# Splitting the RMSNorm of layer 0 into three steps that run one tile apart

## The chip, the cores and the metric

The kernel runs on the eight cores of one Trainium2 chip, each with its share of the tokens (1024 context tokens and 2432 latent tokens with their halo). No core waits for another. The metric is the device time of the slowest core, in microseconds; lower is better.

## The reference, cut to what matters

Two groups of tokens (context `x_prompt`, latent `x_sample`) pass through two layers. Each layer is one modulated pre-norm block with a gated residual. Only the head of layer 0 matters here:

```python
def rms_norm(x, g):
    y = x * rsqrt(mean(x * x, axis=-1) + 1e-6)
    return y * g

def ada_modulate(x, cond, norm_g, w_ada, b_ada):
    shift, scale, gate = split(silu(cond) @ w_ada + b_ada, 3)
    return rms_norm(x, norm_g) * (1 + scale) + shift, gate

h, gate = ada_modulate(y, cond, norm_g, w_ada, b_ada)       # 1024 features a token
a, b, ga, q, k, v, gb = split(h @ w_in, SPLITS_EVEN)         # 1024 x 3584
...                                                          # conv, attention, w_out, then layer 1
```

## The kernel before, in words

A small scheduler class records every operation in program order for five in-order queues (PE, ACT, DVE, POOL, SP) and derives the waits from named buffers. Two of its rules matter. An operation that reads a PSUM buffer counts as a writer of it (`Buf(..., excl=True)`, the lines with `excl_reads`), so two readers of one PSUM bank on different engines wait for each other in program order. And a DMA queue is in order as well: an SP transfer that must wait for its buffer holds up every SP transfer recorded after it.

Layer 0 has a first stage (`stA`, the subject here), a barrier, and then convolution, attention and output projection; layer 1 follows behind another barrier. `stA` is a generator that handles a supertile: four tiles of 128 tokens (the last one three). There are seven: two of context, five of latents. `run_streams` runs two at a time and calls each once in a round up to its next `yield`; both started together and have equally many steps, so supertiles 0 and 1 go in lockstep, then 2 and 3, then 4 and 5, and 6 runs alone. Below they are pair 1, pair 2, pair 3 and the single one, and s0 and s1 are the two streams of a pair. A third generator, `modgen`, gets one step at the end of each round. It prepares the other modulation vectors in pieces of three steps: a DMA issue on SP, a cast of the weights (by turns on DVE and ACT), and a group of matmuls, for "g" pieces (pieces 0 to 7 and 24 to 31) 16 of them followed by two DVE adds into `G`.

A supertile begins with the norm of its tiles (`norm_to_hT`), one tile a step:

1. ACT: `Square` of the tile `Xt` with a row sum, then `Ln` and `Exp` of the 128 sums, which give the reciprocal root `rs` (the statistics).
2. DVE: `xn = Xt * rs` in bf16 (the scaling).
3. PE: eight 128x128 transposes, four into PSUM bank `PSB[0]` and four into `PSB[1]`.
4. The evacuation with modulation into `hT`: four ACT instructions read bank 0, four DVE instructions read bank 1.

Behind step 4 the tile two further on is loaded into the same one of two `X` buffers of its stream (`xload`, SP). After the last tile a supertile issues the loads of the first two tiles of its successor, then come the products with `W0` (`fm_group`, `tm_group`), which need the whole `hT`. Q, K, V and gates go out to HBM by POOL at the end of the supertile.

Engines and lines in the profile are those of the helpers: L279 is any ACT instruction, L287 the DVE scaling, L289 the DVE evacuation, L303 a matmul, L311 a transpose, L268 a DMA issue.

Of the kernel before, what the change touches and what calls it, by code (L numbers as in the profile page):

```python
# [8 lines left out]
ALU = mybir.AluOpType  # L9
AF = mybir.ActivationFunctionType  # L10
# [144 lines left out]
def build_program():  # L155
# [40 lines left out]
    with ExitStack() as es:  # L196
# [12 lines left out]
        PRM = es.enter_context(nc.sbuf_tensor("PRM", [128, 80], F32))  # L209
# [4 lines left out]
        PSB = [es.enter_context(nc.psum_tensor(f"psb{i}", [128, 1024], BF16)) for i in range(2)]  # L214
        bPSF = [Buf(f"psf{i}", True) for i in range(6)]
        bPSB = [Buf(f"psb{i}", True) for i in range(2)]
# [4 lines left out]
        bSM, bG, bMOD, bAM, bIDB, bBDB, bON, bSC, bPRM = (Buf(n) for n in  # L221
                                                             ["SM", "G", "MOD", "AM", "IDB", "BDB", "ON", "SC", "PRM"])
# [4 lines left out]
        def stat():  # L227
            s_ = st_ctr[0] % 8
            st_ctr[0] += 1
            return ST[:, 8 * s_:8 * s_ + 8], stat_bufs[s_]  # L230
# [36 lines left out]
        def dma(q, out, in_, reads=(), writes=()):  # L267
            return S.add(q, lambda e: e.dma_start(out=out, in_=in_), reads, writes, dma=True)  # L268

        def act(out, in_, func, reads, writes, bias=None, scale=None, accum=None):  # L270
            def fn(e):
                kw = {}
                if bias is not None:
                    kw["bias"] = bias
                if scale is not None:
                    kw["scale"] = scale
                if accum is not None:
                    kw["accum_out"] = accum
                return e.activation(out=out, in_=in_, func=func, **kw)  # L279
            return S.add("act", fn, reads, writes)  # L280
# [4 lines left out]
        def tsc(out, in0, s1, s2, op0, op1, reads, writes, eng="dve"):  # L285
            if s2 is None:
                return S.add(eng, lambda e: e.tensor_scalar(out=out, in0=in0, scalar1=s1, scalar2=None, op0=op0),  # L287
                             reads, writes)
            return S.add(eng, lambda e: e.tensor_scalar(out=out, in0=in0, scalar1=s1, scalar2=s2, op0=op0, op1=op1),  # L289
                         reads, writes)  # L290
# [16 lines left out]
        def transposes(lst, reads, writes):  # L307
            def fn(e):
                ins = None
                for (o, i) in lst:  # L310
                    ins = e.transpose(out=o, in_=i, identity=IDB[:])  # L311
                return ins
            return S.add("pe", fn, list(reads) + [bIDB], writes)
# [25 lines left out]
        bMODl = [Buf("MOD0"), Buf("MOD1")]  # L339
        bAMl = [Buf("AM0"), Buf("AM1")]  # L340
# [79 lines left out]
        def Asc(l, ci, k):  # L420
            return AM[:, l * 2 + ci, k:k + 1]

        def Bsc(l, ci, k):
            return MOD[:, l, 2 * k + ci:2 * k + ci + 1]
# [3 lines left out]
        def norm_to_hT(Xt, bX, xn, bxn, junk, bjunk, hT_dst, bhT, l, ci, evac_act=False, rs_pre=None):  # L428
            if rs_pre is not None:
                rs, bs = rs_pre  # L430
            else:
                st_, bs = stat()
                ss, rs = st_[:, 0:1], st_[:, 1:2]
                act(junk, Xt, AF.Square, [bX], [bjunk, bs], accum=ss)
                act(rs, ss, AF.Ln, [bs, bPRM], [bs], bias=PRM[:, 0:1], scale=1.0 / 1024)
                act(rs, rs, AF.Exp, [bs], [bs], scale=-0.5)
            tsc(xn, Xt, rs, None, ALU.mult, None, [bX, bs], [bxn])
            for hf in range(2):
                pb, bpb = PSB[hf], bPSB[hf]
                transposes([(pb[:, j * 128:(j + 1) * 128], xn[:, (hf * 4 + j) * 128:(hf * 4 + j + 1) * 128])  # L440
                            for j in range(4)], [bxn], [bpb])
            for j in range(4):
                for hf in range(2):
                    k = hf * 4 + j
                    pb, bpb = PSB[hf], bPSB[hf]
                    if hf == 0:
                        act(hT_dst[:, k, :], pb[:, j * 128:(j + 1) * 128], AF.Identity, [bpb, bAMl[l], bMODl[l]], [bhT[0]],
                            scale=Asc(l, ci, k), bias=Bsc(l, ci, k))
                    else:
                        tsc(hT_dst[:, k, :], pb[:, j * 128:(j + 1) * 128], Asc(l, ci, k), Bsc(l, ci, k), ALU.mult, ALU.add,  # L450
                            [bpb, bAMl[l], bMODl[l]], [bhT[1]])

        def run_streams(gens, width, stagger=0, bgen=None):
            active = []
            it = iter(gens)
            if stagger:
                g0 = next(it, None)
                if g0 is not None:
                    active.append(g0)
                    for _ in range(stagger):  # L460
                        try:
                            next(g0)
                        except StopIteration:
                            active.remove(g0)
                            break
            while True:
                while len(active) < width:
                    g = next(it, None)
                    if g is None:
                        break  # L470
                    active.append(g)
                if not active:
                    break
                for g in list(active):
                    try:
                        next(g)
                    except StopIteration:
                        active.remove(g)
                if bgen is not None:
                    try:  # L480
                        next(bgen)
                    except StopIteration:
                        bgen = None
            if bgen is not None:
                for _ in bgen:
                    pass
# [4 lines left out]
        X_ = [cf.get(f"X{i}", [1024]) for i in range(4)]  # L491
# [5 lines left out]
        JUNK, bJUNK = cb.get("junk", [1024])  # L497
        XN = [cb.get(f"xn{i}", [1024]) for i in range(2)]
# [27 lines left out]
        def stA(sti, ci, tiles):  # L526
            sl = sti % 2
            nt = len(tiles)
            N = nt * 128
            hT, bhT0 = HT[sl]  # L530
            bhT = HTB[sl]
# [6 lines left out]
            def xload(sti_, jj_):  # L538
                ci_, tiles_ = supertiles[sti_]
                tg_ = tiles_[jj_]  # L540
                Xt_, bX_ = X_[(sti_ % 2) * 2 + jj_ % 2]
                src = xp[tg_ * 128:(tg_ + 1) * 128, :] if ci_ == 0 else xs[(tg_ - 8) * 128:(tg_ - 7) * 128, :]
                dma("sp", Xt_, src, writes=[bX_])
                xloaded.add((sti_, jj_))

            for jj in range(min(2, nt)):
                if (sti, jj) not in xloaded:
                    xload(sti, jj)
            for jj, tg in enumerate(tiles):
                Xt, bX = X_[sl * 2 + jj % 2]  # L550
                xn, bxn = XN[sl]
                norm_to_hT(Xt, bX, xn, bxn, JUNK, Buf("j"), hT[:, :, jj * 128:(jj + 1) * 128], bhT, 0, ci)
                if jj + 2 < nt:
                    xload(sti, jj + 2)
                yield
            if sti + 2 < len(supertiles):
                for jj in range(min(2, len(supertiles[sti + 2][1]))):
# [55 lines left out]
            if ci == 0:  # L613
                for jj, tg in enumerate(tiles):
# [7 lines left out]
                    kss, bs = stat()  # L622
# [16 lines left out]
            else:  # L639
# [10 lines left out]
            yield  # L650

        run_streams((stA(sti, ci, tiles) for sti, (ci, tiles) in enumerate(supertiles)), 2, stagger=0,
                    bgen=modgen(WFq, BGq))
        psf_n[0] = 4
# [306 lines left out]
        if PHASES_DONE >= 3:  # L961
# [10 lines left out]
            JUNK, bJUNK = cb.get("junk", [1024])  # L972
# [5 lines left out]
            XN = [cb.get(f"xn{q}", [1024]) for q in range(NSTR)]  # L978
# [279 lines left out]
```

How the kernel before makes its waits and increments, by code:

```python
            def f(eng):  # L113
                waited = {}
                for idx, op in enumerate(self.ops[e]):
                    for d in sorted(op["deps"], key=str):
                        if d[0] == "op":
                            key = ("op", d[1])
                            val = count[d[1]][d[2]]
                            sem = sems[d[1]]
                        else:
                            key = ("dma", d[1])
                            val = d[2]
                            sem = dma_sems[d[1]]
                        if waited.get(key, 0) >= val:
                            continue
                        eng.wait_ge(sem, val)
                        waited[key] = val
                    if op["fn"] is None:
                        continue
                    ins = op["fn"](eng)
                    if op["dma"]:
                        ins.then_inc(dma_sems[op["ref"][1]], 16)
                    elif idx in count[e]:
                        ins.then_inc(sems[e], 1)
```

## Time and profile before

| | us |
|---|---|
| median of three runs | 2036.97 (2034.07 to 2037.1) |
| the profiled execution | 2037.87 |
| its span on the slowest core, core 3 | 2036.3 |
| spans of all eight cores | 2015.6 to 2036.3 |
| first stage (`stA`), core 3 | about 91 to 691 |
| busy over the span: PE, DVE, ACT | 1371.5 (67%), 786.2 (39%), 724.3 (36%) |

Times in the rows below count from the start of the span of core 3. The busy shares are means over stages of different kind, and the stage touched here has two sorts of stretches that alternate: the norms, where PE does little but transposes, and the products, where it is busy nearly throughout.

### The profile page before, as it was taken

The numbers are of one execution on the slowest core, as the hardware profiler recorded it, in microseconds if no ns is written. First come the engines' busy times: TensorE is split into PE (matmuls) and PEld (weight loads), VectorE is DVE, ScalarE is ACT, GpSimd is POOL, SyncE is SP. The second block draws the span as 40 slices with busy tenths as digits, with TensorE's granted clock in tenths as the row PEclk, the third lists the DMA queues.
The fourth block names the chain that finished last, engine by engine and source line by source line (L and its number), as shares of the span: only waits on it lengthen the run. The fifth ranks groups of instructions, "written<-read, shape, count | busy, mean of one in ns | idle before, by whom it ended". The sixth has DMA issues, their size and how long they took to land.

```text
span 2036.3 us, 30370 instructions; the slowest of 8 cores (2015.6 to 2036.3 us)
## 1 busy us (share of the span) xinstructions
PE 1371.5 (67%) x10272; PEld 790.4 (39%) x10272; DVE 786.2 (39%) x1471; ACT 724.3 (36%) x1382; POOL 97.0 (5%) x154
## 2 busy tenths in 40 slices
PE   0039855974986376237686786876864888878876
PEld 0024322432433164113244343443632656555643
DVE  1034353433323412332524325243342465655564
ACT  1152554275263212223355454554542212121210
POOL 0000020010001100000000000000000000000000
PEclk9999976996997798558786896877665889898887
DMA  9541246235103511241310403104047321111110
GB/s 233 113 131 57 83 133 180 63 105 152 45 11 120 108 20 52 84 150 63 115 43 18 150 1 125 43 1 151 2 129 152 72 84 53 73 53 53 42 63 32
DMA packets 101272, 170.93 MB, mean 84 GB/s; under 512 B 11056, under 2 KB 67840, under 8 KB 100992
## 3 DMA queue, kind: packets, MB, share of 16 engines
q1 hardware_dynamic: 74832, 91.57, 14.5%
q0 software_dynamic: 26288, 77.41, 14.3%
q8 instruction: 85, 1.39, 0.3%
q14 instruction: 67, 0.55, 0.1%
HBM read 136.06 MB, written 51.32 MB: 92 GB/s over the span
## 4 chain that ended last, share of the span: by engine, by line
PE 49%; ACT 15%; DMA 14%; DVE 12%; issue 9%; ACTq 0%; DVEq 0%; POOL 0%; SPq 0%; POOLq 0%
PE psf L303 47%; ACT WKB L279 8%; DMA ZB<-w_in 5%; ACT WK L279 4%; DVE WK L283 3%; DMA WK<-xs 3%; DVE WKB L293 2%; PE psb L311 2%; DMA WK<-ebias 2%; DVE WKB L287 2%; DVE WKB L283 1%; ACT L279 1%; DMA ZB<-cvv 1%; ACT ST L279 1%; DMA WK<-xp 1%
## 5 line engine op out<-in xcount | busy, mean ns | idle before, releaser
L303 PE MATMUL psf<-WKB,ZB 128*128 128x128 bf16 (+4 forms) x4764 | 636.8, 289 | 132.2 <-ACT WKB L279 47.7
L303 PE MATMUL psf<-ZB,WKB 128*128 128x512 bf16 (+3 forms) x2856 | 513.0, 336 | 109.7 <-DVE WKB L297 43.4
L303 PEld LDWEIGHTS psf<-WKB,ZB 128*128 128x128 bf16 (+1 forms) x4764 | 372.7, 101 | 346.7 <-issue 181.8
L279 ACT ACTIVATE WKB<-psf 128x512 bf16<-128x512 f32 (+3 forms) x587 | 288.3, 505 | 433.2 <-PE psf L303 300.2
L303 PEld LDWEIGHTS psf<-ZB,WKB 128*128 128x128 bf16 x2856 | 247.7, 109 | 335.2 <-issue 178.4
L303 PE MATMUL psf<-WKB 128*128 128x65 bf16 (+1 forms) x1584 | 165.2, 241 | 114.6 <-ACT WKB L279 99.4
L311 PE MATMUL psb<-IDB,WKB 128*128 128x128 bf16 x516 | 60.9, 284 | 260.8 <-DVE WKB L287 241.8
L303 PEld LDWEIGHTS psf<-WKB 128*128 128x128 bf16 (+1 forms) x1584 | 98.7, 110 | 200.0 <-issue 183.2
L279 ACT ACTIVATE WKB<-psb,MOD,AM 128x128 bf16<-128x128 bf16 x208 | 95.6, 459 | 207.2 <-PE psb L311 192.3
L283 DVE TENSOR_TENSOR WKB<-WKB,ZB 128x640 bf16<-128x640 bf16 (+1 forms) x136 | 65.9, 485 | 254.7 <-ACT WKB L279 254.7
L311 PEld LDWEIGHTS psb<-IDB,WKB 128*128 128x128 bf16 x516 | 44.8, 127 | 275.6 <-issue 275.6
L279 ACT ACTIVATE WK<-WK 128x512 f32<-128x512 f32 (+4 forms) x96 | 77.7, 809 | 176.0 <-DVE WK L283 121.5
L279 ACT ACTIVATE WK<-psf 128x512 f32<-128x512 f32 (+1 forms) x91 | 53.4, 586 | 171.5 <-PE psf L303 164.3
L283 DVE TENSOR_TENSOR WK<-WK 128x512 f32<-128x512 f32 (+2 forms) x136 | 103.4, 761 | 26.5 <-DMA WK<-xs 13.9
L289 DVE TENSOR_SCALAR WKB<-psb,AM,MOD 128x128 bf16<-128x128 bf16 x208 | 71.6, 344 | 81.8 <-PE psb L311 64.1
L297 DVE CAST WKB<-psf 128x512 bf16<-128x512 f32 x100 | 68.4, 689 | 83.5 <-PE psf L303 83.0
L283 DVE TENSOR_TENSOR WK<-psf,G 128x512 f32<-128x512 f32 x98 | 67.6, 690 | 71.7 <-PE psf L303 63.1
L279 ACT ACTIVATE WKB<-WK 128x1024 bf16<-128x1024 f32 (+3 forms) x57 | 51.9, 910 | 118.5 <-DMA WK<-w_ada 48.4
L293 DVE SCALAR_TENSOR_TENSOR WKB<-WK,psf 128x512 bf16<-128x512 f32 (+1 forms) x59 | 39.5, 670 | 104.4 <-ACT WK L279 104.4
L293 DVE SCALAR_TENSOR_TENSOR WKB<-psf,PRM,WKB 128x128 bf16<-128x128 f32 x192 | 66.5, 349 | 17.6 <-DVE WKB L293 1.9
L279 ACT ACTIVATE WK<-psf,SM 128x512 f32<-128x512 f32 (+1 forms) x56 | 35.9, 641 | 89.3 <-PE psf L303 51.3
L279 ACT ACT_TABLE_LOAD x35 | 44.9, 1283 | 37.6 <-PE psf L303 21.3
(81 smaller groups left out, 667.9 us busy)
## 6 DMA issues: line engine op xcount, KB each, us to landing
WK<-xs SPq DMA_DIRECT2D x36, 512.0 KB, 6.2
WK<-w_ada SPq DMA_DIRECT2D x32, 512.0 KB, 3.9
sY<-WK POOLq DMA_DIRECT2D x25, 512.0 KB, 3.6
WK<-sY SPq DMA_DIRECT2D x25, 512.0 KB, 4.1
WK<-w_ada SPq DMA_DIRECT2D x4, 2048.0 KB, 21.0
WK<-xp SPq DMA_DIRECT2D x16, 512.0 KB, 4.4
ys<-WK POOLq DMA_DIRECT2D x16, 512.0 KB, 2.9
ZB<-w_in POOLq DMA_DIRECT2D x8, 896.0 KB, 9.8
```

Source lines behind the costliest of these rows:

```text
L279: return e.activation(out=out, in_=in_, func=func, **kw)
L283: return S.add(eng, lambda e: e.tensor_tensor(out=out, in0=in0, in1=in1, op=op), reads, writes)
L287: return S.add(eng, lambda e: e.tensor_scalar(out=out, in0=in0, scalar1=s1, scalar2=None, op0=op0), reads, writes)
L289: return S.add(eng, lambda e: e.tensor_scalar(out=out, in0=in0, scalar1=s1, scalar2=s2, op0=op0, op1=op1), reads, writes)
L293: return S.add(eng, lambda e: e.scalar_tensor_tensor(out=out, in0=in0, scalar=scalar, in1=in1, op0=op0, op1=op1), reads, writes)
L297: return S.add(eng, lambda e: e.tensor_copy(out=out, in_=in_), reads, writes)
L303: ins = e.matmul(o, lhsT=l, rhs=r, start=st, stop=sp)
L311: ins = e.transpose(out=o, in_=i, identity=IDB[:])
```

## The change

`norm_to_hT` stays for layer 1. For layer 0 it is split into `norm_stats` (item 1 of the list above), `norm_xnT` (items 2 and 3) and `norm_evac` (item 4), and the loop over the tiles becomes a loop of `nt + 2` steps. Step `stp` evacuates tile `stp - 2`, scales and transposes tile `stp - 1`, issues the load of tile `stp + 1`, and takes the statistics of tile `stp`, in that order. The eight transposes of a tile now go to one bank, `PSB[sl]`, where `sl` is the stream's number, and its eight evacuation instructions alternate between ACT (even `k`) and DVE (odd `k`) on that bank.

```diff
--- before.py
+++ after.py
@@ -450,6 +450,29 @@
                         tsc(hT_dst[:, k, :], pb[:, j * 128:(j + 1) * 128], Asc(l, ci, k), Bsc(l, ci, k), ALU.mult, ALU.add,
                             [bpb, bAMl[l], bMODl[l]], [bhT[1]])
 
+        def norm_stats(Xt, bX, junk):
+            st_, bs = stat()
+            ss, rs = st_[:, 0:1], st_[:, 1:2]
+            act(junk, Xt, AF.Square, [bX], [Buf("j"), bs], accum=ss)
+            act(rs, ss, AF.Ln, [bs, bPRM], [bs], bias=PRM[:, 0:1], scale=1.0 / 1024)
+            act(rs, rs, AF.Exp, [bs], [bs], scale=-0.5)
+            return rs, bs
+
+        def norm_xnT(Xt, bX, xn, bxn, rs, bs, bank):
+            tsc(xn, Xt, rs, None, ALU.mult, None, [bX, bs], [bxn])
+            pb, bpb = PSB[bank], bPSB[bank]
+            transposes([(pb[:, k * 128:(k + 1) * 128], xn[:, k * 128:(k + 1) * 128]) for k in range(8)], [bxn], [bpb])
+
+        def norm_evac(hT_dst, bhT, l, ci, bank):
+            pb, bpb = PSB[bank], bPSB[bank]
+            for k in range(8):
+                if k % 2 == 0:
+                    act(hT_dst[:, k, :], pb[:, k * 128:(k + 1) * 128], AF.Identity, [bpb, bAMl[l], bMODl[l]], [bhT[0]],
+                        scale=Asc(l, ci, k), bias=Bsc(l, ci, k))
+                else:
+                    tsc(hT_dst[:, k, :], pb[:, k * 128:(k + 1) * 128], Asc(l, ci, k), Bsc(l, ci, k), ALU.mult, ALU.add,
+                        [bpb, bAMl[l], bMODl[l]], [bhT[1]])
+
         def run_streams(gens, width, stagger=0, bgen=None):
             active = []
             it = iter(gens)
@@ -546,12 +569,19 @@
             for jj in range(min(2, nt)):
                 if (sti, jj) not in xloaded:
                     xload(sti, jj)
-            for jj, tg in enumerate(tiles):
-                Xt, bX = X_[sl * 2 + jj % 2]
-                xn, bxn = XN[sl]
-                norm_to_hT(Xt, bX, xn, bxn, JUNK, Buf("j"), hT[:, :, jj * 128:(jj + 1) * 128], bhT, 0, ci)
-                if jj + 2 < nt:
-                    xload(sti, jj + 2)
+            rsd = {}
+            for stp in range(nt + 2):
+                if 0 <= stp - 2 < nt:
+                    j2 = stp - 2
+                    norm_evac(hT[:, :, j2 * 128:(j2 + 1) * 128], bhT, 0, ci, sl)
+                if 0 <= stp - 1 < nt:
+                    j1 = stp - 1
+                    Xt, bX = X_[sl * 2 + j1 % 2]
+                    norm_xnT(Xt, bX, XN[sl][0], XN[sl][1], *rsd[j1], sl)
+                    if j1 + 2 < nt:
+                        xload(sti, j1 + 2)
+                if stp < nt:
+                    rsd[stp] = norm_stats(X_[sl * 2 + stp % 2][0], X_[sl * 2 + stp % 2][1], JUNK)
                 yield
             if sti + 2 < len(supertiles):
                 for jj in range(min(2, len(supertiles[sti + 2][1]))):
```

## Rows read from the trace of the kernel before

**Rows 1.** Busy time by stretch: us, busy and count by engine, PE clock, DMA share, GB/s.
```profile
94.93:141.24 46.31, 8.10 (x66) 6.47 (x67) 16.46 (x37) 27.00 (x62) 6.02 (x8) 1.00 0.44 135
290.35:333.15 42.80, 8.29 (x79) 6.84 (x79) 16.95 (x38) 25.57 (x62) 12.01 (x15) 0.50 0.91 240
333.15:450.17 117.02, 106.95 (x560) 47.87 (x556) 39.48 (x62) 52.38 (x84) 3.03 (x5) 0.98 0.25 75
450.17:493.75 43.58, 11.46 (x97) 9.59 (x97) 17.33 (x41) 25.37 (x62) 6.22 (x8) 0.50 0.78 208
611.54:630.85 19.31, 3.04 (x25) 2.36 (x26) 7.46 (x16) 10.33 (x25) 6.80 (x9) 0.53 0.87 273
```

**Rows 2.** Timeline of one tile in pair 3: start, us, engine, operation, idle before.
```profile
456.68 1.05 ACT L279 ACTIVATE WKB<-WK 128x1024 bf16<-128x1024 f32 x1
458.30 0.20 ACT L279 ACTIVATE ST<-ST 128x1 f32<-128x1 f32 x1
458.61 0.75 DVE L287 TENSOR_SCALAR WKB<-WK,ST 128x1024 bf16<-128x1024 f32 x1 [1.80 <-ACT ST L279]
459.51 1.01 PE L311 MATMUL psb<-IDB,WKB 128*128 128x128 bf16 x8 [4.51 <-DVE WKB L287]
460.19 2.12 ACT L279 ACTIVATE WKB<-psb,MOD,AM 128x128 bf16<-128x128 bf16 x4 [1.69 <-PE psb L311]
460.63 1.70 DVE L289 TENSOR_SCALAR WKB<-psb,AM,MOD 128x128 bf16<-128x128 bf16 x4 [1.27 <-PE psb L311]
462.20 1.05 ACT L279 ACTIVATE WKB<-WK 128x1024 bf16<-128x1024 f32 x1
```

**Rows 3.** The tile view of the transpose banks: count, duration ns min/median/max.
```profile
L279 ACT ACTIVATE WKB<-psb,MOD,AM x208: 455/460/462, 99.7 to 1996.9; 128x128 bf16<-128x128 bf16 x104
L289 DVE TENSOR_SCALAR WKB<-psb,AM,MOD x208: 342/344/347, 100.2 to 1996.8; 128x128 bf16<-128x128 bf16 x104
```

**Rows 4.** Timeline: one hand-over from ACT to DVE, one from DVE to ACT.
```profile
641.76 0.49 ACT L279 ACTIVATE WK<-psf 128x384 f32<-128x384 f32 x1 [2.11 <-PE psf L303]
642.49 0.55 DVE L293 SCALAR_TENSOR_TENSOR WKB<-WK,psf 128x384 bf16<-128x384 f32 x1 [2.04 <-ACT WK L279]
...
270.22 0.68 DVE L623 TENSOR_REDUCE ST<-WK 128x8 f32<-128x512 f32 x1
270.99 0.30 ACT L279 ACTIVATE ST<-ST,PRM 128x8 f32<-128x8 f32 x1 [1.79 <-DVE ST L623]
```

**Rows 5.** Timeline at the start of pair 1, with the SP queue (SPq).
```profile
91.02 0.81 SPq L268 DMA_DIRECT2D WK<-xp  x2
94.93 1.06 ACT L279 ACTIVATE WKB<-WK 128x1024 bf16<-128x1024 f32 x1 [34.21 <-DMA WK<-xp]
96.16 1.28 ACT L279 ACT_TABLE_LOAD   x1
98.98 1.27 SPq L268 DMA_DIRECT2D WK<-xp  x3
104.03 1.06 ACT L279 ACTIVATE WKB<-WK 128x1024 bf16<-128x1024 f32 x1 [2.17 <-DMA WK<-xp]
```

**Rows 6.** DMA view, issues from 300 to 306 and 452 to 455: count, KB, us to landing.
```profile
WK<-xs SPq DMA_DIRECT2D x1, 512.0 KB, 12.1
...
WK<-xs SPq DMA_DIRECT2D x1, 512.0 KB, 13.8
```

**Rows 7.** Timeline: the scaling and the load that the two transfers of rows 6 follow.
```profile
303.61 0.75 DVE L287 TENSOR_SCALAR WKB<-WK,ST 128x1024 bf16<-128x1024 f32 x1 [2.08 <-ACT ST L279]
...
453.92 5.85 SPq L268 DMA_DIRECT2D WK<-xs  x2
```

**Rows 8.** Timeline of pair 3: the matmuls and the adds of a "g" piece.
```profile
471.37 1.91 PE L303 MATMUL psf<-ZB 128*128 128x128 bf16 x16
473.38 0.69 DVE L283 TENSOR_TENSOR G<-psf,WK 128x128 f32<-128x128 f32 x2
```

**Rows 9.** Timeline of the single supertile: load, transposes, a late statistic, first product.
```profile
614.62 0.33 SPq L268 DMA_DIRECT2D WK<-xs  x1
614.68 1.01 PE L311 MATMUL psb<-IDB,WKB 128*128 128x128 bf16 x8 [5.13 <-DVE WKB L287]
624.92 1.06 ACT L279 ACTIVATE WKB<-WK 128x1024 bf16<-128x1024 f32 x1 [1.91 <-DMA WK<-xs]
630.85 18.62 PE L303 MATMUL psf<-WKB,ZB 128*128 128x384 bf16 x96 [2.07 <-DVE WKB L289]
```

## The prediction, written before the changed kernel was run

> **What bounds the kernel now.** I looked first at the spans and clocks of the cores (all eight alike, so core 3 stands for them), then at the page's 40 slices, which show PE going idle three times in the first stage, then at the busy time by stretch, cut at the first `Square` and at the first product of each pair [rows 1]. The reader is to see there that the norm of a pair takes 42.8 to 46.3 us, in which PE works 8 to 11 us and ACT, the busiest, 25 to 27; in the products between them PE works 107 of 117 us. So time saved in a norm stretch comes off the end one for one: nothing else is under way, and the barrier behind the stage passes it on. The four norm stretches are 152 us together, the only place that the change can touch.
>
> What sets the pace inside one is in the timeline [rows 2]. From one `Square` to the next it is 5.52 us: statistics 1.82 (456.68 to 458.50), scaling, transposes, then the two evacuations side by side, 2.12 on ACT over 1.70 on DVE. The next tile's `Square` stands behind the evacuation in ACT's queue, so eight tiles are one serial chain. ACT idles 1.69 us a tile, while scaling and transposes run. This idle time, 13.5 us a pair, is what the new order can fill.
>
> **The change part by part.**
>
> *The evacuation.* Today ACT reads one bank and DVE the other. Now both read the same bank in turns, and since a PSUM read counts as a write in the scheduler, each of the eight instructions waits for the one before it on the other engine. Four take 0.46 and four 0.344 us [rows 3]. The hand-overs: ACT to DVE took 0.11 (458.50 to 458.61, [rows 2]) and 0.24 (642.25 to 642.49, [rows 4]), DVE to ACT 0.09 (270.90 to 270.99, [rows 4]). I take 0.17 and 0.12. From the first ACT instruction to the last of DVE that is 4 x 0.46 + 4 x 0.344 + 4 x 0.17 + 3 x 0.12 = 4.26 us, where it was 2.12. ACT is held for 3.64 of them (it leaves after its fourth; the next instruction starts 0.1 before that ends, as in [rows 2]). Bounds: with 0.11 and 0.09 everywhere the evacuation takes 3.9, with 0.24 everywhere 4.9.
>
> A rule of the Trainium skill speaks to this edit. The trace shows ACT and DVE reading two banks at once, 2.12 us over 1.70 [rows 2]. The page "PSUM — Partial Sum Buffer", section "PSUM bank collisions raise a hardware error", says that two engines must not touch the same bank and the same 32 partitions together, two readers included, and have to be kept apart by semaphores. By it the alternation can't be relaxed, and the parallel form needs two banks a tile; the trace of before agrees as far as it goes, for it holds no such overlap on one bank.
>
> *The steady step.* ACT now has evacuation and statistics of a tile with no gap for PE: 3.64 + 1.82 = 5.46 us against 5.52. What is filled is lost again to the hand-overs. DVE (evacuation, then 0.75 for the scaling) keeps pace, with 1 us to spare a step.
>
> *A pair without stalls.* Steps 0 and 1 have no evacuation: 4 x 1.82 = 7.3. Steps 2 and 3: 4 x 5.46 = 21.8, together 29.1. Steps 4 and 5 have no statistics under which scaling could hide. The evacuation s0(2) takes 4.26; DVE then scales s0(3), 0.85 with its wait, before its first instruction of s1(2), of which ACT's has run, so 4.26 - 0.63 = 3.63 remain; 0.85 and 0.1 for s1(3) in the same way, 3.63 for s0(3), 0.15 until PE: 29.1 + 13.5 = 42.6. The last evacuation, s1(3), hides under the products of s0, as it does today. Before: 42.80 and 43.58 [rows 1].
>
> *Two more rounds a pair for `modgen`.* The norm rounds of three pairs hold 18 of its steps instead of 12. Counting rounds (three to a piece, 43 rounds now in pair 1, 39 in pair 2), the matmuls of a "g" piece fall into step 3 of pair 1 and of pair 3. Its DVE adds wait in DVE's queue for the transposes of s1 (1.01) and the 16 matmuls (1.91) [rows 2, 8], behind them stands the evacuation of s0(2). The adds end 3.65 after the last statistics, DVE is wanted 0.63 after them: 3.0 us lost in pair 1 and in pair 3. Today this lies under ACT's evacuation. An ACT cast lands in pair 2 in exchange for one right before it: nothing. In return the product stretches, which PE fills, lose one "g" group and one small group of matmuls: -2.2.
>
> *The loads.* An `X` buffer was loaded two steps ahead of its use, with its reload issued behind the scaling; now the scaling comes one step later, so only one round remains.
> - Pair 1 gains at the start. Today s1's first load stands in SP's queue behind the reload of s0's first buffer, which waits for the scaling: issued from 98.98, used at 104.03 [rows 5]. In the new order all four first loads go out at 91.0 to 92.7; at the spacing seen (5.05 from issue to use) s1's tile is there by about 97, before ACT has finished s0's statistics with its table load, 94.93 + 1.82 + 1.28 = 98.0 [rows 5]. So step 2 begins at 98.0 + 3 x 1.82 = 103.5, the first product at 103.5 + 35.3 + 3.0 = 141.8, against 141.24 now: +0.6.
> - Pair 2: the reload of s0's second buffer leaves 12.5 after the first `Square`, at 302.9. The nearest transfer left at 304.4 (behind the scaling of [rows 7]) and took 12.1 us [rows 6], for the stores of the pair before fill the DMA engines (share 0.91 [rows 1]). Landing 314.9 to 316.5; wanted at 290.35 + 7.3 + 5.46 + 5.46 + 3.64 = 312.2. I take a stall of 2.8 (bounds 0 and 4.3). 42.6 + 2.8 - 42.8 = +2.6.
> - Pair 3: the reload of s0's first buffer leaves at 453.92 as today [rows 7] and lands 13.8 later, 467.7 [rows 6]; it is wanted at 450.17 + 7.3 + 3.64 = 461.1. Today it is wanted a whole round later. Stall 6.7 (bounds 0 and 7.5); the later ones find more time. 42.6 + 6.7 + 3.0 - 43.6 = +8.7.
> - The single supertile has no partner to fill ACT. Counted from 611.54: statistics twice, 3.6; evacuation of tile 0 behind the transposes (615.69, [rows 9]), 4.25 to 8.5; tile 2 lands at 13.4, as today (624.92), and its statistics, to 15.2, stand in ACT's queue before the evacuation of tile 1, which so ends at 19.4; scaling, transposes, evacuation of tile 2: 0.85 + 1.2 + 4.3, first product at 25.9. It was 19.31 [rows 1]: +6.6. Were the load on time, it would be +4.
>
> **Sum.** +0.6 + 2.6 + 8.7 + 6.6 - 2.2 = +16.3 on the profiled execution, 2037.87, so 2054.2; that execution is 0.9 above the median of the runs, hence 2053.3. Nothing behind the barrier changes, so all of it reaches the end.
>
> **Rivals.**
> - *The pipeline pays (faster).* Place: the hand-overs. Price if the alternation were not serial, so that ACT needs 2.02 a tile: pair 1 -12, pair 2 -6 and pair 3 -3 (both then wait 7 to 8 us for a reload), single +1, about 2016. It decides from the point where an evacuation holds ACT for less than 3.6. For it: ACT's 1.69 us of idle time a tile. Against: the buffer rule, and durations that hardly vary [rows 3]. Hand-overs at their lower bound alone, 27 evacuations at 0.36 less, only bring 2053 down to 2044.
> - *A wash.* Reloads land in time, since the next supertile's four loads now leave after the norm and not during it, and hand-overs cost less. Without stalls the sum is 0.6 - 0.2 + 2 + 4 - 2.2 = 4, less 0 to 10: 2031 to 2041, and up to 2044 with a little stall; middle 2037. Against: the transfers in question left before those four loads do, and took 12 to 14 us nonetheless.
> - *Dearer hand-overs.* With 0.2 to 0.24 on both sides an evacuation costs 0.4 to 0.6 more, 27 of them 11 to 17 us: 2066. For it: the one hand-over behind an ACT read of PSUM in [rows 4] is the 0.24.
>
> **How the numbers follow.** Forecast (2044 to 2062) 0.60; dearer hand-overs 0.15; a wash 0.14; the pipeline pays 0.11. Under 0.2% (4 us) a measurement tells nothing: faster means under 2032.9, slower over 2041.0. Faster: 0.11 and a little of the wash, 0.13. Same: most of the wash, 0.11. Slower: the rest, 0.76. The range runs from the middle of the wash to dear hand-overs: 2037 to 2067.
>
> **What the profile after would show.** Right: the evacuation as single ACT and DVE instructions in turns, about 4.3 us a tile, never overlapping; one tile a 5.4 to 5.5 us; in pair 3 ACT waiting 6 to 7 us for a load of `xs` before its fifth `Square`; in pair 1 s1's first `Square` at 98, not 104; an idle DVE of 3 us before the "g" adds of pair 1 and 3; 25 to 26 us in the single one. Wrong: ACT and DVE busy at once on a bank; norm stretches under 40 us; no wait of ACT for a load in pair 3; or a difference that lies behind 690 us.

## The result, and the profile after

The changed kernel is slower. Over 10 runs each its median is 2046.13 us, that of the kernel before 2037.03; the ratio is 1.0053 with a 95% interval of 1.0039 to 1.0067, which is 8 to 14 us, 10.8 in the middle. The forecast was 16.3 us slower, range 2037 to 2067. (Some runs of either kernel fell in a slower state of the chip; the ratio leaves them out.)

Busy time by stretch, first `Square` of a pair to its first product, and the products of pair 2. The columns are those of [rows 1], core 3 again.

```profile
95.76:139.88 44.12, 9.81 (x81) 7.94 (x82) 16.45 (x40) 26.07 (x62) 6.11 (x8) 1.00 0.56 165
287.76:331.31 43.55, 8.83 (x88) 7.27 (x89) 16.60 (x39) 25.82 (x63) 11.64 (x15) 0.50 0.89 264
331.31:451.85 120.54, 109.43 (x576) 49.76 (x576) 40.38 (x66) 52.39 (x83) 2.96 (x4) 0.98 0.24 72
451.85:501.76 49.91, 11.12 (x96) 9.17 (x97) 17.57 (x45) 24.88 (x62) 6.60 (x9) 0.51 0.64 183
618.97:641.45 22.48, 3.04 (x25) 2.36 (x26) 6.96 (x16) 10.20 (x25) 7.20 (x9) 0.52 0.71 234
```

Pair 1 fell from 46.31 to 44.12 us, pair 2 rose from 42.80 to 43.55, pair 3 from 43.58 to 49.91, the single supertile from 19.31 to 22.48. ACT's busy time in each is as before within 1 us: nothing was added to its work, only waits. The third row is a surprise: the products of pair 2, whose code no edit touches, took 120.54 us instead of 117.02.

One of these comparisons starts from a wrong place. The first stretch of [rows 1] ends at 141.24, and that is not the first product of pair 1: it is the end of the last transposes (140.23 + 1.01). Behind them the kernel before runs the matmuls of a "g" piece, and the first product starts 1.5 us later, as its timeline shows:

```profile
141.03 1.91 PE L303 MATMUL psf<-ZB 128*128 128x128 bf16 x16
142.74 1.49 PE L303 MATMUL psf<-WKB,ZB 128*128 128x512 bf16 x3
```

From first `Square` to first product the norm of pair 1 took 47.81 us before, so it fell by 3.7 and not by 2.2; the products behind it were 1.5 shorter before than that cut makes them.

The timeline of one tile, pair 1, stream s1, answers to [rows 2] and [rows 3].

```profile
109.15 0.44 ACT L279 ACTIVATE WKB<-psb,MOD,AM 128x128 bf16<-128x128 bf16 x1
109.69 0.34 DVE L289 TENSOR_SCALAR WKB<-psb,AM,MOD 128x128 bf16<-128x128 bf16 x1 [0.99 <-ACT WKB L279]
110.14 0.46 ACT L279 ACTIVATE WKB<-psb,MOD,AM 128x128 bf16<-128x128 bf16 x1 [0.55 <-DVE WKB L289]
110.77 0.34 DVE L289 TENSOR_SCALAR WKB<-psb,AM,MOD 128x128 bf16<-128x128 bf16 x1 [0.73 <-ACT WKB L279]
111.21 0.46 ACT L279 ACTIVATE WKB<-psb,MOD,AM 128x128 bf16<-128x128 bf16 x1 [0.61 <-DVE WKB L289]
...
112.64 1.04 ACT L279 ACTIVATE WKB<-WK 128x1024 bf16<-128x1024 f32 x1
112.91 0.34 DVE L289 TENSOR_SCALAR WKB<-psb,AM,MOD 128x128 bf16<-128x128 bf16 x1 [0.73 <-ACT WKB L279]
...
114.36 0.44 ACT L279 ACTIVATE WKB<-psb,MOD,AM 128x128 bf16<-128x128 bf16 x1
```

ACT and DVE take turns and never overlap on a tile. The evacuation takes 4.10 us (109.15 to 113.25) where it took 2.12, a hand-over 0.17 from ACT to DVE (110.60 to 110.77) and 0.10 back (111.11 to 111.21). From one evacuation to the next it is 5.21 us: the pipeline does fill ACT, but mostly with waiting for DVE.

The start of pair 1, against [rows 5]; the "g" piece behind step 3 of pair 1; the reloads in pairs 2 and 3, against [rows 6, 7]; and the single supertile, against [rows 9], all from the timeline:

```profile
95.76 1.06 ACT L279 ACTIVATE WKB<-WK 128x1024 bf16<-128x1024 f32 x1 [41.39 <-DMA WK<-xp]
98.78 1.04 ACT L279 ACTIVATE WKB<-WK 128x1024 bf16<-128x1024 f32 x1
100.50 1.04 ACT L279 ACTIVATE WKB<-WK 128x1024 bf16<-128x1024 f32 x1
...
125.29 1.91 PE L303 MATMUL psf<-ZB 128*128 128x128 bf16 x16
127.31 0.69 DVE L283 TENSOR_TENSOR G<-psf,WK 128x128 f32<-128x128 f32 x2 [2.97 <-PE psf L303]
128.34 0.46 ACT L279 ACTIVATE WKB<-psb,MOD,AM 128x128 bf16<-128x128 bf16 x1 [3.12 <-DVE WKB L289]
...
310.63 1.06 ACT L279 ACTIVATE WKB<-WK 128x1024 bf16<-128x1024 f32 x1 [1.49 <-DMA WK<-xs]
...
455.48 1.96 SPq L268 DMA_DIRECT2D WK<-xs  x2
469.09 1.06 ACT L279 ACTIVATE WKB<-WK 128x1024 bf16<-128x1024 f32 x1 [6.78 <-DMA WK<-xs]
...
621.73 0.33 SPq L268 DMA_DIRECT2D WK<-xs  x1
629.28 1.06 ACT L279 ACTIVATE WKB<-WK 128x1024 bf16<-128x1024 f32 x1 [2.15 <-DMA WK<-xs]
641.45 8.84 PE L303 MATMUL psf<-WKB,ZB 128*128 128x384 bf16 x36 [4.44 <-DVE WKB L289]
```

The reader is to see four things. The second `Square` of pair 1 starts right behind s0's statistics instead of 9.1 us after the first. DVE idles 2.97 us before the adds of a "g" piece, and ACT waits 3.12 us before its second evacuation instruction, where it waits about 0.6 otherwise. In pair 3 ACT waits 6.78 us for a tile whose load left at 455.48. In the single supertile the same kind of wait is 2.15, for a load that landed 7.5 us after its issue; the forecast had taken 10.2.

### The profile page after: what moved, and what is told of

The parts are those of the page before. It is cut to its first block, busy times and chain, and to the rows that moved or that the text cites. A ratio compares the mean times of both kernels' runs of the same rounds, so it can differ in the third digit from the quotient of the medians.

```text
span 2043.5 us, 30510 instructions; the slowest of 8 cores (2022.7 to 2043.5 us)
## 1 busy us (share of the span) xinstructions
PE 1371.7 (67%) x10272; PEld 788.3 (39%) x10272; DVE 783.7 (38%) x1471; ACT 721.0 (35%) x1382; POOL 99.2 (5%) x154
## 4 chain that ended last, share of the span: by engine, by line
PE 49%; ACT 14%; DMA 14%; DVE 12%; issue 9%; DVEq 1%; ACTq 0%; POOL 0%; SPq 0%; POOLq 0%
PE psf L303 48%; ACT WKB L279 8%; DMA ZB<-w_in 5%; ACT WK L279 4%; DVE WK L283 3%; DMA WK<-xs 3%; DVE WKB L293 2%; DMA WK<-ebias 2%; DVE WKB L283 1%; ACT L279 1%; DVE WKB L289 1%; PE psb L311 1%; DVE WKB L287 1%; DMA sY<-WK 1%; DMA ZB<-w_out 1%
## 5 line engine op out<-in xcount | busy, mean ns | idle before, releaser
L293 DVE SCALAR_TENSOR_TENSOR WKB<-psf,PRM,WK 128x512 bf16<-128x512 f32 (+1 forms) x32 | 23.0, 718 | 91.7 <-ACT WK L279 91.7
## 6 DMA issues: line engine op xcount, KB each, us to landing
ZB<-w_in POOLq DMA_DIRECT2D x8, 896.0 KB, 10.2
```

The source lines that it names most:

```text
L293: return S.add(eng, lambda e: e.scalar_tensor_tensor(out=out, in0=in0, scalar=scalar, in1=in1, op0=op0, op1=op1), reads, writes)
```

## The experiments

Each is compared with the kernel before on the same chip. Ratios are turned into microseconds with 2036.5. The windows shown are of each run's slowest core; where a reading needs it, the median or the spread of all eight cores is given, cut at the same two events.

**One bank per reading engine, in the pipeline**

```diff
-            pb, bpb = PSB[bank], bPSB[bank]
-            transposes([(pb[:, k*128:(k+1)*128], xn[:, k*128:(k+1)*128]) for k in range(8)], [bxn], [bpb])
+            for hf in range(2):              # hf 0 is read by ACT only, hf 1 by DVE only
+                pb, bpb = PSB[hf], bPSB[hf]
+                o = bank * 512               # each stream has its own half of the columns
+                transposes([(pb[:, o+j*128:o+(j+1)*128], xn[:, (hf*4+j)*128:(hf*4+j+1)*128]) for j in range(4)], [bxn], [bpb])
```

Not shown: `norm_evac` follows suit, its four ACT instructions read bank 0 and its four DVE instructions bank 1.

> The changed kernel, but the eight transposes of a tile go to two PSUM banks again: features 0 to 511 of both streams to bank 0 (each stream its own half of the columns), which only ACT reads, the rest to bank 1, which only DVE reads. Three-step pipeline, loads and everything else stay. My theory (the hand-overs between ACT and DVE eat what the pipeline fills): an evacuation falls from 4.1 to about 2.1 us, a steady step from 5.21 to 3.8, the pair stretches by 7 to 8 us where no load is late; the late loads of pairs 2 and 3 grow by 2 to 4, so in all 20 us less than the changed kernel, about 10 less than the kernel before. Rival (the lost 10 us are loads and modgen, hand-overs are hidden): at most 5 less than the changed kernel.

Measured: ratio 0.9928 (0.9905 to 0.9951), 15 us faster than the kernel before and 25 faster than the changed one. Two stretches of its slowest core (5), pairs 1 and 3:

```profile
95.82:130.11 34.29, 9.80 (x80) 7.94 (x81) 16.34 (x40) 26.10 (x62) 5.33 (x7) 1.00 0.67 210
432.85:483.30 50.45, 11.40 (x96) 9.46 (x97) 17.36 (x45) 25.01 (x62) 6.20 (x9) 0.50 0.74 181
```

In the timeline of its pair 3 the wait inside, and in the view of waits (total, times, longest) all of ACT's waits for loads from 270 to 660 us:

```profile
453.38 1.06 ACT L279 ACTIVATE WKB<-WK 128x1024 bf16<-128x1024 f32 x1 [11.55 <-DMA WK<-xs]
```

```profile
ACT WKB L279 <- DMA WK<-xs: 28.7, 5, 11.6
```

Where no load is late (pair 1) the norm falls by 10 us, from 44.12 to 34.29. In pair 3 the faster norm only waits longer for the same load, 11.55 us on this core. Over the eight cores pair 3 took 43.6 to 51.2 us, median 45.8, against 49.8 in the changed kernel, so most cores gained a little there. Both halves of the theory show, though not in the forecast sizes: the norm of pair 1 fell by 10 us and not by 7 to 8, and ACT's waits for loads grew from 9.5 to 21 us in the median of the cores, more than 2 to 4 a pair. The rival (at most 5 us) is out.

**A third `X` buffer, one bank as in the change**

The edit, abridged:

```diff
+        XK = [(WK[:, kvo:kvo+1024], [K32 bufs]), (WK[:, kvo+1024:kvo+2048], [V32 bufs])]   # free in latent supertiles
+        # latents: tile 2 goes there and is loaded with tiles 0 and 1, tile 3 follows the scaling of tile 0
-                    if j1 + 2 < nt:
-                        xload(sti, j1 + 2)
+                    if j1 + npre(sti) < nt:      # npre is 3 for latents, 2 for context
+                        xload(sti, j1 + npre(sti))
```

> The changed kernel with a third X buffer per stream for the latent supertiles (in the space of the K32 and V32 tiles, which only context supertiles use), so that the load of tile 2 no longer waits for the scaling of tile 0; pair 1 is left as it is. My theory (reloads come one round too late): the 6.8 us wait in pair 3, the 1.5 in pair 2 and the one in the single supertile go; about 10 us less than the changed kernel, no difference from the kernel before. Rival (DMA engines are full with the stores of the pair before, so the wait moves to the next load): 0 to 4 less.

Measured: ratio 0.9971 (0.9940 to 1.0001). That is 6 us faster than before, not clear of no difference, and some 17 us (by both intervals 10 to 24) faster than the changed kernel. From its slowest core, pair 3 and the single supertile:

```profile
450.54:493.61 43.07, 11.11 (x97) 9.00 (x98) 17.48 (x45) 24.76 (x62) 6.48 (x9) 0.51 0.68 201
610.89:631.91 21.02, 3.03 (x24) 2.35 (x25) 6.95 (x16) 10.19 (x25) 7.20 (x9) 0.53 0.69 225
```

ACT's waits for loads, the same window:

```profile
ACT WKB L279 <- DMA WK<-xs: 1.0, 1, 1.0
```

In the changed kernel that row read

```profile
ACT WKB L279 <- DMA WK<-xs: 10.4, 3, 6.8
```

The 9.4 us of waits are gone, and 49.91 us of pair 3 are 43.07: the wait didn't move to the next load, as the rival had it. On all eight cores pair 3 is at 43.1 to 43.5 and no wait for a load is over 1.5. The stretches give 9 us in all, the runs rather more; where the rest comes from the traces don't show.

**`modgen` held for two rounds of a norm**

```diff
-                yield                                        # in the loop over nt + 2 steps
+                yield ("hold" if stp in (3, 4) else None)    # no modgen step in these rounds
```

> The changed kernel, but modgen gets no step in rounds 3 and 4 of each norm (counted from 0), so it advances as often per supertile as in the kernel before and its g pieces fall elsewhere. My theory (3.0 us of blocked DVE in pair 1 and in pair 3, and one or two g pieces that moved into the products of pair 2, which are 3.5 us longer now): 5 to 9 us less than the changed kernel; the products of pair 2 back at 117 us. Rival (a piece costs the same wherever it stands): no difference, within 2 us.

Measured: ratio 1.0031 (1.0017 to 1.0045), 4.5 us better than the changed kernel. The two intervals overlap slightly, so the size is uncertain: by both together 0.4 to 8.5. The products of pair 2 and the norm of pair 1:

```profile
95.80:137.35 41.55, 9.80 (x80) 7.93 (x81) 15.86 (x38) 26.09 (x62) 6.66 (x8) 1.00 0.58 168
...
330.27:447.17 116.90, 106.86 (x552) 47.79 (x552) 39.26 (x62) 52.23 (x83) 3.02 (x5) 0.98 0.23 71
```

The products are back from 120.54 to 116.90 us and PE issues 24 matmuls fewer in them, and pair 1 is 2.6 shorter. It is so on every core: 116.6 to 118.3 us, where the changed kernel has 120.0 to 121.4. So the longer products came from `modgen` pieces that the two extra rounds pushed there. What the hold takes out there and at the adds partly returns elsewhere (in the median of the cores, products of pair 1 +1.2 and of pair 3 +1.9), which leaves the total under the 5 to 9 expected.

**The one bank alone, without the pipeline**

The edit, abridged:

```diff
-            for hf in range(2): ... transposes of half a tile to PSB[hf], ACT reads PSB[0], DVE reads PSB[1]
+            pb, bpb = PSB[xb_[0]], bPSB[xb_[0]]; xb_[0] ^= 1
+            transposes(... 8 to pb ...)
+            for k in range(8): act(...) if k % 2 == 0 else tsc(...)     # both on pb
```

> The kernel before without the pipeline, but with the other half of the change alone: eight transposes of a tile to one bank (banks by turns from tile to tile), evacuated by ACT and DVE alternately. My theory: ACT is held 3.6 instead of 2.0 us and starts 0.4 later, since it waits for all eight transposes; from 5.5 to 7.5 us a tile, 27 tiles, 50 to 55 us slower than the kernel before. That puts the pipeline by itself at -40 to -45. Rival (the alternation is cheap, since the other engine's work lies beside it): under 15 us slower.

Measured: ratio 1.0219 (1.0201 to 1.0236), 45 us slower. Pairs 2 and 3 of its slowest core:

```profile
302.81:360.40 57.59, 8.34 (x80) 6.89 (x81) 17.34 (x38) 25.17 (x61) 11.48 (x15) 0.50 0.67 190
477.23:533.37 56.14, 10.65 (x97) 8.88 (x97) 17.23 (x41) 25.17 (x61) 6.15 (x8) 0.54 0.58 162
```

From one `Square` to the next in the timeline of pair 3, with ACT's first read:

```profile
499.79 1.04 ACT L279 ACTIVATE WKB<-WK 128x1024 bf16<-128x1024 f32 x1
502.68 1.01 PE L311 MATMUL psb<-IDB,WKB 128*128 128x128 bf16 x8 [6.49 <-DVE WKB L287]
503.79 0.46 ACT L279 ACTIVATE WKB<-psb,MOD,AM 128x128 bf16<-128x128 bf16 x1 [2.19 <-PE psb L311]
...
507.29 1.04 ACT L279 ACTIVATE WKB<-WK 128x1024 bf16<-128x1024 f32 x1
```

A tile takes 7.50 us instead of 5.52 here, as expected. A pair grew by 13 to 15 us and not by 16: seven tiles count, for the last evacuation lies under the products. I had multiplied by all 27, so the 50 to 55 expected were too many. This is the price of the bank edit by itself; it holds the turns and, in a serial norm, also the 0.4 us a tile for which ACT now waits for all eight transposes. The changed kernel is only 11 us slower than before, so the pipeline, with its late loads, gives back about 34 of the 45.

**Two banks and the third buffer together**

The edits of the first two experiments.

> The changed kernel with two of the edits together: two banks a tile, one per reading engine, and the third X buffer for the latent supertiles. My theory (hand-overs and late loads are separate losses, and the pipeline pays once both are gone): pair 3, 44 to 50 us with the two banks alone, comes down to 36 to 38 and the single supertile to 15; 24 to 28 us less than the kernel before, near 2010. Rival (with a faster norm the DMA engines, full with the stores of the pair before, become the bound): pairs 2 and 3 stay above 40, about 14 less, as with two banks alone.

Measured: ratio 0.9817 (0.9802 to 0.9831), median 1999.0 us, 37 us faster than before. All four norms of its slowest core:

```profile
96.50:130.86 34.36, 9.80 (x80) 7.93 (x81) 16.36 (x40) 26.16 (x62) 6.24 (x8) 1.00 0.67 212
279.14:314.58 35.44, 8.83 (x88) 7.27 (x89) 16.70 (x39) 25.85 (x63) 11.91 (x15) 0.50 0.87 246
435.38:468.65 33.27, 10.86 (x97) 8.85 (x97) 17.39 (x45) 24.80 (x62) 6.22 (x9) 0.53 0.90 259
586.07:599.35 13.28, 3.04 (x24) 2.35 (x25) 7.11 (x16) 10.12 (x25) 7.20 (x9) 0.54 0.88 290
```

A tile of pair 3 in its timeline, and ACT's waits for loads as above:

```profile
449.55 1.70 DVE L289 TENSOR_SCALAR WKB<-psb,AM,MOD 128x128 bf16<-128x128 bf16 x4 [0.84 <-PE psb L311]
449.70 2.09 ACT L279 ACTIVATE WKB<-psb,MOD,AM 128x128 bf16<-128x128 bf16 x4
451.16 0.75 DVE L287 TENSOR_SCALAR WKB<-WK,ST 128x1024 bf16<-128x1024 f32 x1
451.70 1.04 ACT L279 ACTIVATE WKB<-WK 128x1024 bf16<-128x1024 f32 x1
...
453.42 1.54 ACT L279 ACTIVATE WKB<-psb,MOD,AM 128x128 bf16<-128x128 bf16 x3
```

```profile
ACT WKB L279 <- DMA WK<-xs: 3.6, 1, 3.6
```

This is what the change was after. The two evacuations lie side by side again, DVE scales the next tile under ACT's evacuation, and ACT goes from one evacuation to the next in 3.72 us (449.70 to 453.42), with no gap. The norms sum to 116 us against 153.5 (152 [rows 1] and the 1.5 of pair 1), in the median of eight cores 114 against 151, which is the whole gain. It is more than I expected (pair 3 at 36 to 38, the single one at 15): with two banks alone ACT waited for loads 28.7 us in all on the slowest core and 21 in the median, here 3.6 and about 1. The difference, 20 to 25, fits the 23 us between the two kernels. The DMA engines were not the bound.

**The same with `modgen` held**

> As before it, and modgen held for two rounds of each norm. My theory (the g piece blocks DVE for 3 us before an evacuation, in pairs 1 and 3): 4 to 6 us less than without the hold, about 30 less than the kernel before, near 2006. Rival (the gain of the hold comes only with the alternating evacuation, which needs DVE for its second instruction): within 2 us of the version without the hold.

Measured: ratio 0.9822 (0.9804 to 0.9840), median 1999.3 us, no different. The rival is right as far as the time goes; that the piece costs less once DVE's reads no longer wait for ACT one by one is likely, not shown. Something of the hold does show inside the stage: the norms sum to 110.5 us in the median of the cores, 3.5 less than without it, and the products to 1.2 more. Behind the first product of the single supertile the median core took 1402 us here and 1395 without the hold; there the cores of the kernel before already lie between 1391 and 1405. Whether that is chance isn't settled, and the interval of 7 us would hide most of the difference.

**The kernel before with the third buffer**

> The kernel before with the third X buffer alone. It is the control of the experiment that put this buffer into the changed kernel. My theory (the load was late only because the pipeline uses the tile a round sooner): nothing, within 3 us of the kernel before, at most the 1.9 us of the single supertile on a core that has this wait. Rival (the third buffer helps by itself, by moving loads out of the time of the stores): 5 us or more less than the kernel before.

Measured: ratio 1.0003 (0.9994 to 1.0013). Pairs 2 and 3 of its slowest core:

```profile
292.01:335.45 43.44, 8.48 (x81) 7.00 (x83) 17.56 (x39) 25.83 (x63) 11.78 (x15) 0.50 0.82 244
452.55:495.98 43.43, 11.26 (x97) 9.43 (x98) 17.42 (x43) 25.62 (x62) 6.22 (x8) 0.54 0.65 197
```

The buffer is worth nothing to the serial norm. The late loads belong to the pipeline.

## Why the prediction was right, and where it was off

The mechanism held (turns on one bank, reloads a round late, adds that block DVE) but for the products; the sum came out at 16.3 where the runs say 10.8. By stretch, difference to the kernel before in us, pair 1 cut at its real first product:

| term | forecast | core 3 | median of eight cores |
|---|---|---|---|
| norm of pair 1 | -0.9 | -3.7 | -3.6 |
| norm of pair 2 | +2.6 | +0.8 | +0.8 |
| norm of pair 3 | +8.7 | +6.3 | +6.3 |
| single supertile | +6.6 | +3.2 | +5.3 |
| products | -0.7 | +3.2 | +1.2 |

- *The starting point of pair 1.* The forecast set its first product, 141.8, against 141.24, the end of the last transposes, and had +0.6; against the real one, 142.74, it is -0.9. The 1.5 us are the "g" matmuls before it, which the forecast took out of the products (-2.2, here -0.7). So this misreading moves a term and leaves the sum.
- *The evacuation.* Forecast 4.26 us and ACT held for 3.64; measured 4.10 and 3.49 (109.15 to 112.64). The hand-over back was 0.10, not 0.12. The experiment with the one bank alone showed its price, 45 us over the kernel, and that with two banks what is won without it. Shown.
- *The steady step.* Forecast 5.46, measured 5.21. Of the 0.25 the evacuation gives 0.15 and the statistics 0.10: I had taken them at 1.82 us, and with another ACT instruction right behind they hold ACT for 1.72 (98.78 to 100.50), since the next begins 0.1 before the last ends. An estimate for pair 1 from these figures: 8 x 0.10 + 7 x 0.16 (4.26 against 4.10) + 0.5 at the adds = 2.4 of the 2.8 us that it came out shorter than forecast.
- *The first loads.* s1's first `Square` forecast at 98.0, measured at 98.78, of which 0.83 is a later start of the stage. Shown by the trace.
- *The adds of the "g" piece.* Forecast a loss of 3.0 in pairs 1 and 3; ACT waited 3.12 where it does 0.6 otherwise, so 2.5, in pair 1 (128.34) and again in pair 3 (490.03). Holding `modgen` shortened pair 1 by 2.6.
- *The late load of pair 3.* Forecast 6.7, measured 6.78, and gone with a third buffer. In pair 2 I had 2.8; core 3 has 1.49 (ACT at 310.63), the others 0 to 4.5, so the bounds (0 and 4.3) were the better part of this term.
- *The single supertile.* Two terms were mis-sized: its load landed after 7.5 us instead of 10.2, and 19.31 as the starting point held a wait of 1.9 for the same load on core 3 alone. The other seven cores were at 16.9 before; after the change all eight are at 21.6 to 23.0, 5.3 more in the median.
- *The products.* The one step that was wrong in sign. I counted that `modgen` steps moved into the norms and concluded that the products lose work. For pairs 1 and 3 that holds (-1.1 and -1.2 in the median of the cores; +0.3 and -0.6 on core 3). But moving everything by two rounds a pair also brought two "g" pieces, those of rounds 79 and 82, from the norm of pair 3 forward into the products of pair 2. There the kernel before has one "g" group (at 440.4), the changed one three:

```profile
430.04 1.05 PE L303 MATMUL psf<-ZB 128*128 128x128 bf16 x16
440.31 1.06 PE L303 MATMUL psf<-ZB 128*128 128x128 bf16 x16
448.76 1.05 PE L303 MATMUL psf<-ZB 128*128 128x128 bf16 x16
```

Against these 32 matmuls more stands one small group of 8 less, 24 in all, which is also the difference to the stretch with `modgen` held (576 and 552). PE's busy time in the stretch rose by 2.5 us of the 3.5 that it grew. The held `modgen` leaves one "g" group there and takes the 3.5 back. In the norm of pair 3, where PE was mostly idle, the same two pieces had cost less: before, it took 43.58 us, and that of pair 2, which holds none of them, 42.80.

The column of core 3 adds up to 9.8 and that of the medians to 9.9, beside the 10.8 of the runs. With the later start of the stage (0.83) core 3 has 10.6, and yet its span grew by 7.2 only, since everything behind the first product of the single supertile took 1402.1 us instead of 1405.4 on this core. No edit explains these 3 us, and the cores of one kernel differ by more (1391 to 1405 before). That one core's terms and the runs agree this well is in part luck.

Of the rivals, "the pipeline pays" fell for the change as made but named the right place: once ACT isn't held by hand-overs the kernel is 15 us faster, and 37 once the loads are in time. I had put such a kernel at 2016. Two banks alone gave 2022, since the waits for loads (11.6 and 5.7 us on the slowest core in pairs 3 and 2, and more waits behind them) were longer than the 7 to 8 assumed, and I had not asked what a third buffer would add. "Dearer hand-overs" is out by 0.17 and 0.10 us. "A wash" had the loads in time; they weren't, and with the third buffer that puts them in time the kernel's 2033 lies in its 2031 to 2041.

## What to carry to other kernels

Two engines that must evacuate one PSUM bank in turns gain next to nothing over one: the eight instructions took 4.10 us, and an estimate from the four of each in [rows 2] is 4.2 for eight on ACT alone and 3.4 on DVE alone. Give each reading engine a bank of its own, and let streams share the bank by columns. When a stage is pipelined over tiles, a buffer that now lives a round longer may need one more copy, or its reload comes a round late; look at the landing time of that load in the busiest stretch, not at the median. A background generator that advances once a round is part of the schedule: more rounds move its pieces into other stretches.

## What the runs showed of the hardware

A hand-over cost 0.17 us from ACT to DVE (0.10 after the first instruction of a tile) and 0.10 from DVE to ACT, so alternating 128x128 evacuations of 0.46 and 0.34 us ran at 1.07 us a pair, 34% over the work itself. A 512 KB load took 12 to 14 us behind the stores of the pair before [rows 6], when the DMA engines were at a share of 1.0 (300 to 316 and 452 to 468 us). It took 3.6 where it had them nearly to itself (150 GB/s in these 3.6 us, of which the load itself is 146), as the DMA view of the kernel before has it for the issue at 123.6:

```profile
WK<-xs SPq DMA_DIRECT2D x1, 512.0 KB, 3.6
```

An earlier issue, not fewer bytes, made it harmless: the DMA share of pair 3 rose to 0.90 in the fastest kernel and its norm still took 33 us.
